# The second gate of each recurrence tile on TensorE's off-diagonal quadrants, its sigmoid moving the halves back

**Profile.** The page is one execution under the profiler, slowest core; times in us unless marked ns, Lnnn a source line. Parts: engine busy times, 40 slices in busy tenths (PEclk is TensorE's granted clock), DMA queues, the critical chain, the costliest instruction groups (busy, mean ns, idle before and its releaser), DMA issues.

```text
span 403.8 us, 3633 instructions; the slowest of 8 cores (395.9 to 403.8 us)
## 1 busy us (share of the span) xinstructions
PE 262.8 (65%) x1240; PEld 123.2 (31%) x1240; DVE 246.0 (61%) x499; ACT 88.8 (22%) x143; POOL 180.7 (45%) x154
## 2 busy tenths in 40 slices
PE   5899987799998669995816363460722615409086
PEld 1475553463662135675602020110100101002031
DVE  0973999999999942273579925849046073270640
ACT  2803231166495621041141100110000000000000
POOL 2631170404312200006567675758656566574870
PEclk9599999989999858887665757575685975957669
DMA  6999999965959999816999999999999999999994
GB/s 142 341 329 338 348 316 326 340 227 164 287 161 303 332 333 338 260 64 155 311 325 317 305 314 322 323 330 312 299 330 309 330 307 314 342 304 332 284 339 181
DMA packets 32859, 117.45 MB, mean 291 GB/s; under 512 B 3652, under 2 KB 3908, under 8 KB 32584
## 3 DMA queue, kind: packets, MB, share of 16 engines
q0 software_dynamic: 18432, 67.12, 51.1%
q1 hardware_dynamic: 14408, 50.10, 38.5%
HBM read 116.94 MB, written 0.26 MB: 290 GB/s over the span
## 4 chain that ended last, share of the span: by engine, by line
DMA 25%; PE 24%; DVE 23%; issue 20%; POOL 6%; ACT 2%; SPq 0%; POOLq 0%; DVEq 0%; ACTq 0%
PE bank L1277 5%; DMA ring<-v_emb,expert 5%; PE bank L1216 5%; DVE xc L709 4%; DMA rows_early<-v_emb,expert 4%; DMA ring<-u_emb,expert 4%; DMA x_wide<-late_halves 4%; PE bank L1320 3%; POOL rows_in L457 2%; DMA rows_in<-v_emb,expert 2%; DVE rows_in L999 2%; DMA rows_early<-u_emb,expert 2%; DMA rows_in<-u_emb,expert 2%; DMA ib<-x_t 2%; POOL ring L457 2%
## 5 line engine op out<-in xcount | busy, mean ns | idle before, releaser
L1320 PE MATMUL bank<-ring,w_sel 128*64 128x512 f32 x100 | 32.3, 784 | 40.6 <-DMA ring<-v_emb,expert 30.7
L999 DVE CUSTOM_DVE_ANT_0 ring<-ring,x_wide 128x1024 f32<-128x1024 f32 x26 | 31.8, 1225 | 41.7 <-DMA ring<-u_emb,expert 41.0
L408 POOL TENSOR_TENSOR w_lo<-ring,w_hi 128x1024 fp32r<-128x1024 f32 x8 | 21.7, 2715 | 70.0 <-ACT w_hi L474 66.1
L457 POOL DMA_INDIRECT rows_in<-u_emb,expert x21 | 22.0, 1047 | 59.0 <-DVE expert L976 49.0
L1320 PE MATMUL bank<-rows_in,w_sel 128*64 128x512 f32 x76 | 24.0, 761 | 26.0 <-DVE w_sel L1013 22.2
L1320 PE MATMUL bank<-rows_early,w_sel 128*64 128x512 f32 x64 | 19.7, 748 | 29.3 <-DVE w_sel L1013 27.3
L999 DVE CUSTOM_DVE_ANT_0 rows_in<-rows_in,x_wide 128x1024 f32<-128x1024 f32 x21 | 25.2, 1223 | 19.1 <-DMA rows_in<-u_emb,expert 18.9
L596 ACT ACTIVATE acts<-dots 128x8 f32<-128x8 f32 x8 | 1.7, 209 | 155.0 <-DVEq L1002 132.1
L457 POOL DMA_INDIRECT ring<-u_emb,expert x26 | 26.5, 1021 | 16.4 <-issue 5.9
L457 POOL DMA_INDIRECT ring<-v_emb,expert x25 | 28.8, 1151 | 11.0 <-issue 8.9
L1104 PE MATMUL bank<-ring,xg_near 128*64 128x512 f32 x128 | 29.2, 598 | 1.6 <-DVE kv L740 1.6
(11 more groups left out here) (241 smaller groups left out, 501.1 us busy)
## 6 DMA issues: line engine op xcount, KB each, us to landing
ring<-slabs SPq DMA_DIRECT2D x74, 512.0 KB, 17.4
rows_early<-slabs SPq DMA_DIRECT2D x8, 512.0 KB, 9.6
ib<-x_t SPq DMA_DIRECT2D x8, 256.0 KB, 8.6
row<-rows SPq DMA_DIRECT2D x1, 1344.0 KB, 22.7
keys<-sub_keys SPq DMA_DIRECT2D x1, 1024.0 KB, 17.0
gw<-gates_w SPq DMA_DIRECT2D x1, 512.0 KB, 17.9
rows_wide<-slabs SPq DMA_DIRECT2D x1, 512.0 KB, 5.9
after_lower<-slabs SPq DMA_DIRECT2D x1, 512.0 KB, 6.8
```

The source lines that it names most:

```text
L408: pool.tensor_tensor(w_lo[:, m % 2, :], place(("lru", m)), w_hi[:, m % 2, :].bitcast(F32), ALU.subtract).then_inc(w_lo_ready, 1)
L457: pool.indirect_dma_start(rows_of(i), None, (u_emb, v_emb)[table], bass.IndirectOffsetOnAxis(expert[:, r, GROUPS * h2 + g:GROUPS * h2 + g ...
L999: v.tensor_tensor_reduce(slot, slot, x_wide[:], 1.0, 0.0, ALU.mult, ALU.add, dots[:, batch % 2, g:g + 1]).then_inc(dot_done, 1)
L1320: last = mm(bank[OUT_BANK][OWN * h:OWN * (h + 1), :], w_sel[:, batch % 2, g, :], rows_of(i)[:, HALF * h:HALF * (h + 1)], start=(batch == 0 ...
```

**Old kernel.**

| | us |
|---|---|
| median of 3 runs | 405.89 (405.25 to 406.40) |
| the profiled execution | 405.57 |
| its span on the slowest core, 6 | 403.8 |
| spans of the eight cores | 395.9 to 403.8 |
| PE, DVE, ACT, POOL busy on core 6 | 262.8, 246.0, 88.8, 180.7 |
| gate matmuls (L1093), busy, 64 records | 16.6 |
| DMA moved | 117.45 MB, mean 291 GB/s |

**Task.**

```python
def rglru_branch(xb, gb, conv_w, conv_b, w_rg, b_rg, w_ig, b_ig, lru_L):
    B, S, _ = xb.shape
    xp = jnp.pad(xb, ((0, 0), (CONV_WIDTH - 1, 0), (0, 0)))
    xc = conv_b + sum(conv_w[k] * xp[:, k:k + S] for k in range(CONV_WIDTH))
    xblk = xc.reshape(B, S, LRU_BLOCKS, LRU_BLOCK)
    r = jax.nn.sigmoid(jnp.einsum('bsnd,nde->bsne', xblk, w_rg) + b_rg).reshape(B, S, LRU_WIDTH)
    i = jax.nn.sigmoid(jnp.einsum('bsnd,nde->bsne', xblk, w_ig) + b_ig).reshape(B, S, LRU_WIDTH)
    log_a = LRU_C * r.astype(jnp.float32) * jax.nn.log_sigmoid(lru_L.astype(jnp.float32))
    a = jnp.exp(log_a)
    mult = jnp.sqrt(-jnp.expm1(2.0 * log_a))
    u = mult * (i * xc).astype(jnp.float32)
...
    _, h = lax.associative_scan(combine, (a, u), axis=1)
    return (h * jax.nn.gelu(gb.astype(jnp.float32))).astype(xb.dtype)
```

**Change tried.** The gate blocks of a tile keep their four matmuls, but the second gate (g = 1) now writes each half to the other half of bank 3: its matmuls use the rows of half h and the columns of half 1 - h. The order is (gate 0, half 0), (gate 0, half 1), (gate 1, half 0), (gate 1, half 1). ACT reads bank 3 by halves, from the partitions where they stand, and writes them to those where they belong, with the bias of the target partitions: two ACTIVATEs of 64 partitions in place of one of 128. The signals are as before, each on the last instruction.

```diff
--- before.py
+++ after.py
@@ -492,7 +492,11 @@
                     act.wait_ge(h_ready, m - PLACES + 1)
                 act.wait_ge(gate_mm, m + 1)
                 a(rb[:, m % PLACES, :], bank[2][:], ACT.Sigmoid, bias=col("b_rg", m))
-                a(ib[:, m, :], bank[3][:], ACT.Sigmoid, bias=col("b_ig", m)).then_inc(gate_sig, 1)
+                for h in range(2):
+                    at, other = (slice(HALF_P * n, HALF_P * (n + 1)) for n in (h, 1 - h))
+                    last = a(ib[at, m, :], bank[3][other, :], ACT.Sigmoid,
+                             bias=vec[at, VEC["b_ig"] + m:VEC["b_ig"] + m + 1])
+                last.then_inc(gate_sig, 1)
 
             def decay(m):
 
@@ -1088,9 +1092,9 @@
                     pe.wait_ge(gate_sig, m)
                 pe.wait_ge(gw_loaded, 16)
                 pe.wait_ge(conv_ready, m + 1)
-                for g, h in ((0, 0), (1, 1), (0, 1), (1, 0)):
-                    at = slice(HALF_P * h, HALF_P * (h + 1))
-                    last = mm(bank[2 + g][at, :], gw[at, g, m, :], xc[at, m % PLACES, :], start=True, stop=True)
+                for g, h in ((0, 0), (0, 1), (1, 0), (1, 1)):
+                    at, to = (slice(HALF_P * n, HALF_P * (n + 1)) for n in (h, (h + g) % 2))
+                    last = mm(bank[2 + g][to, :], gw[at, g, m, :], xc[at, m % PLACES, :], start=True, stop=True)
                 last.then_inc(gate_mm, 1)
 
             def folded(name, x, ks=range(KB)):
```

**Estimate beforehand.** The bound was PE's end of `lru_tile(7)` plus a full DMA queue, which set the landing of `late_halves`. Three gate blocks (tiles 3 to 5) at 0.86 us gave 405.9 - 2.6 = 403.3 us, range 401.8 to 406.3.

**Effect.** The edit saved 0.82% of the run time.

The kernel with the change took 403.66 us (median of 8 runs), the one before 406.0 in the same comparison (median of 8). The ratio is 0.9918 [0.9893, 0.9942], 0.8% faster: on 406.0 us that is 3.3 us, with an interval from 2.4 to 4.3, where the two medians differ by 2.3. The profiled execution took 403.38 us.

A forecast was written before the change was run, and what follows sets the result against it.

The forecast's parts named there:

- Block and overlap: PE gate blocks: four matmuls on different quadrants overlap fully, saving 0.86 us per block, 1.93 to 1.07 us.
- Rivals 1 and 3: Gate blocks: still two matmuls at a time, 405.9 us, chance 0.12; or three rounds of matmuls, 408.5 us, chance 0.09.
- rival 1: Gate blocks stay at 1.9 us, as different row halves don't write one bank together: 405.9 us, chance 0.12.
- Which blocks count: PE's path to `lru_done` 8: only the gate blocks of tiles 3, 4 and 5 count, 2.6 us together.
- 0.86 us in tile 3: Tile 3's gate block on PE: full overlap removes two of four rounds, 2 x 0.43 = 0.86 us.
- The queue: DMA queue behind `lru_done` 8: the landing of `late_halves` moves along, from 144.99 to 142.4.
- The probabilities were just free: PE's transposes of the probabilities come at 105.45, just behind DVE's L810 ending at 105.12: 0.3 us of room.
- The price on ACT: Second gate's sigmoid cut in two: 0.59 us more per tile, gates ready 0.3 us earlier, nothing on the path.
- The other five blocks are worth nothing: Gate blocks of tiles 0 to 2, 6 and 7: 4.3 us of PE time, swallowed by waits for DVE.
- The clock: PE idling ahead of tile 6's block may lower the clock; `g_attn` matmuls slow some us, covered by the 7.6 us wait.
- Rival 4: Tile 3's gate block, at half clock, gives 1.7 us instead of 0.86: 402.4 us, chance 0.12.
- Rival 2: Gain lost in the DMA-bound stretch behind 183 us or at the transposes of the probabilities: 405.2 us, chance 0.09.

The follow-up runs named there:

- e1: The changed kernel with the new gate blocks and cut sigmoids on tiles 3 to 5 alone: 400.06 us, 0.9942 of before.
- e6: The changed kernel with the gate matmuls of tiles 3 to 5 issued twice: 401.51 us, 1.0009 of before.
- e2: The changed kernel with the new gate blocks and cut sigmoids on tiles 0, 1, 2, 6 and 7 alone: 402.59 us, 1.0013 of before.
- e7: The changed kernel plus four filler matmuls on zeros, two ahead of each wait for heads: 398.66 us, 0.9921 of before.
- e3: The changed kernel's matmuls with one sigmoid of 128 partitions, halves left swapped: 399.17 us, 0.9932 of before.
- e4: The old kernel's matmuls with the second gate's sigmoid cut in two, without the move between halves: 400.44 us, 0.9970 of before.
- e5: The changed kernel run again, unaltered, on the chip of the experiments: 399.60 us, 0.9959 of before.

**Why the prediction was right, and where it was not.**

The forecast was 403.3 us, the median came out at 403.66.

**Block and overlap: right.** The block went from 1.93 to 1.09 us (forecast 1.07), with four records in the first 0.44 us and eight in flight. Rivals 1 and 3 fall with this row. The Trainium skill's rule in TensorEngine Tiling (Array Packing), Gotcha 1: PSUM Pressure, on which rival 1 stood, would have left the block at 1.93 us; the measurement decides against it for this pattern, where the two row halves write different partitions of a bank. The Trainium skill's PSUM — Partial Sum Buffer, section "PSUM bank collisions raise a hardware error", puts the limit between two engines at bank and quadrant (there 32 partitions), and two row tiles as colliding where they write one bank in one quadrant. The 1.09 us here, with the halves in different quadrants of the bank, agree with that.

**Which blocks count: right.** Tiles 3 to 5 carry 2.5 us (e1) and give it back when doubled (e6). Tiles 0 to 2, 6 and 7 carry nothing on that stretch (e2).

**0.86 us in tile 3: right by luck.** The block was taken as if nothing else ran beside it. But in before the scores, which come next, start while its last pair still runs. Timelines of PE, before on core 3, which has full clock here:

```profile
81.53 0.66 PE L1163 MATMUL bank<-mat,q 128*128 128x128 f32 x4 [2.21 <-DVEq L785]
...
83.37 0.32 PE L1172 MATMUL bank<-k_t,q_t 64*64 64x128 f32 x1
83.45 0.60 PE L1093 MATMUL bank<-xc,gw 64*64 64x512 f32 x2
...
85.35 0.50 PE L1082 MATMUL bank<-x_hi,w_hi 128*128 128x512 f32 x1
```

And e7 on core 6, also at full clock:

```profile
84.52 0.50 PE L1086 MATMUL bank<-x_hi,w_hi 128*128 128x512 f32 x1
```

From q to the recurrence's next tile that is 85.35 - 81.53 = 3.82 us and 84.52 - 81.17 = 3.35: at full clock the new block is worth 0.47 us there. Before and after on core 6 have half clock in this stretch, and there it goes from 86.88 - 81.40 = 5.48 to 85.30 - 80.70 = 4.60, 0.88 us less. So the half clock made up for what the overlap with the scores takes. Tile 4's stretch gave 0.82 us and tile 5's 0.88 on core 6, near the 0.86 forecast.

**The queue: right by the medians, not on core 6.** Over the eight cores the landing follows `lru_done` 8 at 28.2 us in before, after and e2, though the gates of tile 7 moved in the last two. But a single core's queue scatters, from 26.9 to 29.2 us in before and from 26.4 to 30.5 in after. On core 6 it went from 29.2 to 26.4. That is why the landing came at 138.94 and not near 142.4, and the first gather, 3 us ahead of my "near 180.6", with it. The probabilities were just free: L814 ends at 101.65 + 2.03 = 103.68, PE starts them at 104.79. There were 1.1 us of room, more than the 0.3 forecast, since DVE too came earlier:

```profile
101.65 2.03 DVE L814 TENSOR_TENSOR sc<-sc,stats 128x1024 f32<-128x1024 f32 x1
```

DVE's last product, which I held still at 145.94, came earlier as well, at 143.92; nothing waited for it.

**The price on ACT: wrong.** "I take one more at the pitch of this one, 0.59" was the step; the tile costs 0.95 us more. A sigmoid of 64 partitions costs 0.68 to 0.69, and once it is moved it no longer starts under the one before. So a tile's gates are not ready 0.3 us earlier but about 0.1 later. The cover was there, and e3 shows it: no ACT cost on q to `lru_done` 8.

**"The other five blocks are worth nothing": incomplete.** On the path from q it is so. But q itself moved against the first gate block, by +0.2 us in after, -0.5 in e4 and -0.8 in e3. For e4, e3 and the two cases within before it goes with which of DVE's small operations start under POOL's; for the 0.2 us of after the cause stays open. I had treated everything ahead of the q heads as ending in the wait for DVE, and not asked when DVE itself would be done.

**The clock: misplaced.** I looked for a fall ahead of tile 6's block, where the `g_attn` matmuls would take it. What mattered was the one ahead of tile 3. Before, two cores of eight had no half clock in that block (1.93 us), while six took 2.85 to 3.60; in after all eight have it (1.73 to 1.99 us). So cores 1 and 3 gained nothing there, and the other six more than 0.86 in the block itself. Rival 4 had this mechanism (1.7 instead of 0.86 in tile 3), but the sum stays at 2.5 us, and e7 shows that some 1.2 us more of path lay in it. With the new blocks on tiles 0 to 2 and no fillers (after, e2, e5, e6) all 32 cores have half clock in tile 3's block; with the old ones (before, e1, e4) 5 of 24 are free of it. In the first group PE idles 1.7 us ahead of the k heads, in the second 0.8, and with e7's fillers, placed in these waits, it doesn't idle there at all. So PE's idle time is the likely link; the fillers change it and the clock together.

**The size: the path as forecast, the time within its noise.** I took 2.6 us off the path, and the path gave 2.5. Both intervals of the time, 2.4 to 4.3 us and 0.6 to 2.7 (e5), hold 2.6. Of the 3.3 us by which the mean core ended earlier in the two profiled executions, 1.1 went with the clock between landing and gather and 0.6 came behind the gather, and neither was forecast. Rival 2, a gain given back in the part that is bound by DMA, is not excluded for some of it: in the experiments the medians of the time moved by 1.7, 1.8, 1.9 and 0.9 us (e1, e5, e6, e7) where the path moved by 2.6, 2.6, 2.6 and 1.2. The intervals, about 1 us each way, don't show that loss, and one profiled execution of each kernel has more spread from the gather to the end (217.6 to 220.6 us by the medians) than the amounts in question.

**What to carry to other kernels.**

Four 64x64 matmuls that use four different quadrants of the array ran together here, in 1.09 us where two pairs took 1.93, with the two row halves in one bank but on different partitions of it. Count such a gain only for the blocks that no wait swallows, and in each only what the next stage did not already cover (0.47 of 0.84 us in tile 3 at full clock): find the wait that ends last ahead of the stretch and the resource behind it, and check both by applying the change to those blocks alone. When PE gets faster ahead of a wait, look at the granted clock just behind that wait, as part of the gain can go there, and at what DVE and POOL do at the same moment.

**What the runs showed of the hardware beyond that.**

- An ACTIVATE on 64 partitions by 512 took 0.68 to 0.69 us, like one on 128 partitions (0.69). One that moves its halves began only at the end of the one before (84.02), one that doesn't began 0.11 us earlier.
- A DVE operation on 8 elements, started under a POOL tensor operation, lasted until that ended: 2.41 and 1.18 us, where others take 0.17.
- PE's work between landing and gather took 34.8 to 36.0 us on cores with a mean granted clock of 0.88 to 0.91, and 37.9 to 39.2 on those with 0.74 to 0.78.
- Four matmuls on zeros, two ahead of each wait for heads (the second pair 1.88 us, in the wait of 2.20), kept the granted clock at 1.00 (2.4 GHz) behind it, where it was 0.50 without them, and took 1.2 us off the path. The kernel was 0.9 us faster by the medians, within the intervals.
